# Moving all of a block's depthwise-conv work on VectorE to the block's end in a joint attention kernel

## The chip, the cores and the metric

The kernel runs on one core of one Trainium2 chip. The time is the device time of one execution in microseconds (us); the time of a kernel is the median of its runs. The five engines of a core each work through their own list of instructions in order and meet through semaphores: TensorE (PE in the profile: matmuls and transposes; PEld are its weight loads), VectorE (DVE), ScalarE (ACT), GpSimd (POOL) and SyncE (SP), the last two mostly issuing DMAs here.

## The reference, cut to what matters

One decoder layer for 1024 prompt tokens and 32 sample tokens (8 requests of 4). It has two feed-forward half steps, and between them a token mix that is part attention, part causal depthwise convolution, then one output projection:

```python
def token_mix(n, prm, q_pos, attend, conv_hist):
    z = n @ prm['w_in']
...
    att = attend(q_nope, q_pe, ckv, kpe)
    v = u[..., :CONV_CH] * jax.nn.sigmoid(u[..., CONV_CH:])
    v_ext = jnp.concatenate([conv_hist, v], axis=1)
    c = lax.conv_general_dilated(v_ext, prm['conv_w'][:, None, :], window_strides=(1,),
                                 padding='VALID', dimension_numbers=('NWC', 'WIO', 'NWC'),
                                 feature_group_count=CONV_CH) + prm['conv_b']
    c = jax.nn.silu(layernorm(c, prm['g_cn'], prm['b_cn']))
    out = jnp.concatenate([att, c], axis=-1) @ prm['w_o']
```

The prompt attention is causal over blocks of 128 queries, with 8 heads; the sample attention reads 2048 cached positions per request through a page table. The convolution has 512 channels and 31 taps and needs nothing of the attention. The softmax of one block of one head is a row maximum, an exponential with a row sum, a reciprocal, and a scaling of the probabilities.

## The kernel before, in words

The stages follow one another: first feed-forward (about the first 40% of the time), input projection with the gates, the joint attention, output projection, second feed-forward, the per-layer embedding. The feed-forwards are long runs of matmuls. The change touches the joint attention alone, from about 1010 us to about 1325 us of the span.

**Work of the joint attention.** The 8 heads go in 4 pairs, the 1024 queries in 8 blocks of 128, which gives 32 steps (`STEPS`), 8 to a pair. Block i of a pair has scores that are (i+1)*128 wide: 128, 256, and so on to 1024. In this text a block is named by that width. Beside the prompt's blocks, every step carries one or two slots of the sample attention (`SLOTS_AT`): S scores a tile of the cache, N the new keys and the maximum, T, U and V transpose and multiply the probabilities, W and O finish. Pairs 0 and 2 carry the S slots and end with N; pairs 1 and 3 carry the V slots and end with W and O. The cache tiles (`tT` for S, `tN` for V) come by DMA into two buffers each; a load is issued when the tile two slots back has been used.

**Order on the engines.** It is written out by hand, one list to an engine, each looping over the steps s. In step s:

- TensorE: scores of block s+1, head 0 (lines 646 and 648); transposes of block s, head 0 (660); scores of s+1, head 1; the first slot; values of s-1 (671); transposes of s, head 1; further slots.
- ScalarE: exponentials of s+1, head 0 (1139, two instructions: the activation and the read of its accumulator); copies of the transposes (1150); exponentials of s+1, head 1; the high part of the values (1165); copies for the slots; scaling of s+1, head 1 (1159).
- VectorE: the loop at lines 1777 to 1804, below.

Scores of block s+2, head 0 wait until the exponentials of s+1, head 0 have read the bank. Where a pair ends, the projections for the next pair (564, 579) run on TensorE between the last blocks.

**VectorE's loop.** `peak(s, hh)` (line 1725) is the row maximum of block s for one head of the pair: it waits for the scores and releases the exponentials. `inverse` (1731) is the reciprocal of the row sum: it waits for the exponentials. `scale_first` is the reciprocal and the scaling of head 0 (1738); the reciprocal of head 1 lets ScalarE scale that head. `low_av` (1744) is the low part of the values. The convolution is spread over the steps: there are 4 chunks of 128 channels with 31 taps each, 124 taps, each an instruction over 128x1024 elements (1714; the first tap of a chunk is 1717). `convolve(n)` takes the next n taps from a list; between taps stand the sample tokens' products (1686, `windows`) and sums (1695, 1697), which are taken when the list comes to them. How many taps a step takes is set by

```python
TAPS_AT = (2, 2, 3, 3, 3, 4, 4, 10)
```

so that the steps that prepare blocks 256, 384, 512, 640, 768, 896 and 1024 take 2, 2, 3, 3, 3, 4 and 4 taps, and the last step of a pair takes 10. In the first seven steps of a pair, one tap stands between the maximum and the reciprocal of each head, and the rest behind the slot's maximum (1753).

Of the kernel before, what the change touches and what calls it, by code (L numbers as in the profile page):

```python
# [99 lines left out]
def block_of(s):  # L100
    return divmod(s, QB)
# [49 lines left out]
def program(nc, wstream, pairw, wpe_d, wn_d, ukT_d, xT, hist, gains, trig, ident_d, tri_d, smask_d, cache,  # L151
# [1196 lines left out]
    def _(ve):  # L1348
# [333 lines left out]
        def sample_products(c):  # L1682

            first = vs[:, c, :, 0:DEC_T]
            w = gain[:, W_CONV + c * TAPS:W_CONV + (c + 1) * TAPS].rearrange("p (a b x) -> p a b x", a=1, b=1)
            step.hit(nc.vector.tensor_tensor(windows[:, :, :, :],
                                             bass.AP(tensor=first.tensor, offset=first.offset,
                                                     ap=list(first.ap) + [[1, TAPS]]),
                                             w.broadcast_to([P, DEC_B, DEC_T, TAPS]), ALU.mult))

        def sample_sums(c):

            acc = cacc[:, c, SEQ:ROWS]
            step.sync()
            step.hit(nc.vector.reduce_sum(acc.rearrange("p (b t) -> p b t", b=DEC_B), windows[:, :, :, :], AX.X))
            step.sync()
            step.hit(nc.vector.tensor_scalar(acc, acc, gain[:, B_CONV + c:B_CONV + c + 1], None, ALU.add))

        def convolve(n):

            while n and taps:
                c, x = taps.pop(0)
                if x == "products":
                    sample_products(c)
                    continue
                if x == "sums":
                    sample_sums(c)
                    continue
                n -= 1
                acc, src = cacc[:, c, 0:SEQ], vext[:, c, x:x + SEQ]  # L1710
                w = gain[:, W_CONV + c * TAPS + x:W_CONV + c * TAPS + x + 1]
                if x:
                    ve.wait_ge(dve_step, written[c])
                    step.hit(nc.vector.scalar_tensor_tensor(out=acc, in0=src, scalar=w, in1=acc, op0=ALU.mult,  # L1714
                                                            op1=ALU.add))
                else:
                    step.hit(nc.vector.tensor_scalar(acc, src, w, gain[:, B_CONV + c:B_CONV + c + 1], ALU.mult, ALU.add))
                written[c] = step.n

        def peak(s, hh):  # L1720

            p, i = block_of(s)
            u = 2 * s + hh
            ve.wait_ge(s_ready, u + 1)
            nc.vector.reduce_max(stat[:, 4 + u % 4:5 + u % 4], psf[:, 1024 * hh:1024 * hh + (i + 1) * P], AX.X,  # L1725
                                 negate=True).then_inc(s_max, 1)

        def inverse(s, hh):
            u = 2 * s + hh
            ve.wait_ge(s_exp, u + 1)  # L1730
            return nc.vector.reciprocal(stat[:, 12 + u % 4:13 + u % 4], stat[:, 8 + u % 4:9 + u % 4])

        def scale_first(s):
            p, i = block_of(s)
            w, u = (i + 1) * P, 2 * s
            step.hit(inverse(s, 0))
            step.sync()
            nc.vector.tensor_scalar(pr[:, s % 2, 0, 0:w], pr[:, s % 2, 0, 0:w], stat[:, 12 + u % 4:13 + u % 4], None,
                                    ALU.mult).then_inc(p_norm[0], 1)

        def low_av(s):
            p, i = block_of(s)
            ve.wait_ge(av_hi, s + 1)
            nc.vector.tensor_tensor(n_lo[:, p, i * P:(i + 1) * P], ps[:, 6, 0:P],
                                    n_hi[:, p, i * P:(i + 1) * P].bitcast(f32), ALU.subtract).then_inc(av_lo, 1)

        def sample_step(op, g, c):

            if op in "NO":
                ve.wait_ge(b_ready, B_ORDER.index((op, g, c)) + 1)  # L1750
            if op == "S":
                ve.wait_ge(s_copied, TILES * g + c + 1)
                step.hit(nc.vector.reduce_max(stat2[:, c:c + 1], SS[:, c * TOK:(c + 1) * TOK], AX.X))
            if op == "N":
                nc.vector.tensor_tensor(SS[:, PAST:PAST + NEW], ps[:, 7, TOK:TOK + NEW], smask[:, g, :], ALU.add)                    .then_inc(n_masked, 1)
                ve.wait_ge(n_masked, g + 1)
                step.hit(nc.vector.reduce_max(stat2[:, TILES:TILES + 1], SS[:, PAST:PAST + NEW], AX.X))
                step.sync()
                nc.vector.reduce_max(stat2[:, 9:10], stat2[:, 0:TILES + 1], AX.X, negate=True).then_inc(ss_max, 1)
            if op == "W":  # L1760
                ve.wait_ge(a_ready, g + 1)
                step.hit(nc.vector.reduce_sum(stat2[:, 14:15], stat2[:, 10:14], AX.X))
                step.sync()
                step.hit(nc.vector.reciprocal(stat2[:, 15:16], stat2[:, 14:15]))
                step.sync()
                nc.vector.tensor_scalar(olat[:, :], ps[:, 7, 0:KV_RANK], stat2[:, 15:16], None, ALU.mult)                    .then_inc(olat_ready, 1)
            if op == "O":
                nc.vector.tensor_copy(olatT[:, :, g, :], ps[:, 7, TOK:2 * TOK].rearrange("p (c n) -> p c n", c=VC))                    .then_inc(ot_done, 1)
# [8 lines left out]
        for s in range(STEPS):  # L1777
            p, i = block_of(s)
            ends = i == QB - 1
            slots = SLOTS_AT[s]  # L1780
            more = TAPS_AT[i]
            if not ends:
                peak(s + 1, 0)
                convolve(1)
                scale_first(s + 1)
                peak(s + 1, 1)
                convolve(1)
                inverse(s + 1, 1).then_inc(s_recip, 1)
                more -= 2
            if i:  # L1790
                low_av(s - 1)
            for op in slots[0]:
                sample_step(*op)
            convolve(more)
            for slot in slots[1:]:
                for op in slot:
                    sample_step(*op)
            if ends:
                low_av(s)
            if ends and p < PAIRS - 1:  # L1800
                peak(s + 1, 0)
                peak(s + 1, 1)
                scale_first(s + 1)
                inverse(s + 1, 1).then_inc(s_recip, 1)
# [249 lines left out]
```

## Time and profile before

| | us |
|---|---|
| median of 3 runs (2348.46 to 2354.15) | 2348.98 |
| the profiled execution | 2356.53 |
| its span on the chip | 2354.9 |
| TensorE busy, share of the span | 2225.7, 95% |
| VectorE busy, share of the span | 1228.1, 52% |
| ScalarE busy, share of the span | 641.2, 27% |

A share of busy time is a mean over stages with different limits, so a stage is read by itself: the table of windows gives busy time and the granted TensorE clock (1.00 is full speed) of a stretch, the timeline gives the instructions of an engine in order with the idle time before each and what ended it, and the chain of waits gives what was last to be ready at each point.

### The profile page before, as it was taken

How to read it: one execution, taken by the hardware profiler on the slowest of the kernel's cores; microseconds unless marked ns; L12 is line 12 of the kernel's file. 1: busy time of each engine (PE TensorE's matmuls, PEld its weight loads, DVE VectorE, ACT ScalarE, POOL GpSimd, SP SyncE). 2: the span in 40 equal slices, each digit the busy share in tenths (PEclk: the TensorE clock that was granted, in tenths of full speed). 3: DMA queues.
4: the chain of work that ended last, by engine and by line, in shares of the span. 5: the costliest groups of instructions: out<-in, count | busy, mean ns of one | idle time of the engine just before them, and what ended most of it. 6: DMA issues, size and time to landing. Idle time of an engine off the chain costs nothing.

```text
span 2354.9 us, 35810 instructions
## 1 busy us (share of the span) xinstructions
PE 2225.7 (95%) x14198; PEld 2114.0 (90%) x14198; DVE 1228.1 (52%) x1832; ACT 641.2 (27%) x1060; POOL 86.8 (4%) x154
## 2 busy tenths in 40 slices
PE   6999999999999899968888799999999999999896
PEld 6999999999999899845556599999999999999896
DVE  6544344444445754247887745544344444445846
ACT  5211111111112323135555523211111111113523
POOL 0000000000000000021332000000000000000000
PEclk9999999999999999978999999999999999999998
DMA  4111111111111331082553311111111111111202
GB/s 150 45 45 36 53 36 53 53 45 45 36 49 40 103 99 71 13 143 70 149 158 115 121 45 55 45 46 36 53 36 53 53 44 45 36 47 43 74 26 74
DMA packets 62824, 149.39 MB, mean 63 GB/s; under 512 B 12177, under 2 KB 34146, under 8 KB 62482
## 3 DMA queue, kind: packets, MB, share of 16 engines
q1 hardware_dynamic: 53330, 121.13, 16.8%
q0 software_dynamic: 8176, 25.54, 3.9%
q10 hardware_dynamic: 1232, 1.54, 0.2%
q8 instruction: 58, 0.95, 0.2%
q14 instruction: 28, 0.23, 0.0%
HBM read 137.76 MB, written 10.42 MB: 63 GB/s over the span
## 4 chain that ended last, share of the span: by engine, by line
PE 82%; DVE 10%; ACT 4%; DMA 2%; issue 1%; SPq 1%; POOLq 0%; POOL 0%; ACTq 0%; DVEq 0%
PE ps L476 25%; PE ps L478 25%; PE ps L477 25%; DVE cacc L1714 2%; PE ps L564 2%; PE ps L646 1%; DVE stat L1725 1%; DMA tT<-in_cacheT 1%; PE ps L671 1%; PE ps L842 1%; ACT pr L1139 1%; DMA raw<-in_wstream 1%; DVE rstd L1370 1%; PE ps L702 1%; ACT sq L908 1%
## 5 line engine op out<-in xcount | busy, mean ns | idle before, releaser
L476 PE MATMUL ps<-n_hi,wlo 128*128 128x352 f32 x2832 | 925.3, 327 | 26.5 <-DVE wlo L1353 10.9
L478 PE MATMUL ps<-n_hi,whi 128*128 128x352 f32 x2832 | 915.8, 323 | 0.0
L477 PE MATMUL ps<-n_lo,whi 128*128 128x352 f32 x2832 | 914.4, 323 | 0.0
L476 PEld LDWEIGHTS ps<-n_hi,wlo 128*128 128x128 f32 x2832 | 536.1, 189 | 30.6 <-DVE wlo L1353 11.8
L477 PEld LDWEIGHTS ps<-n_lo,whi 128*128 128x128 f32 x2832 | 537.5, 190 | 2.1
L478 PEld LDWEIGHTS ps<-n_hi,whi 128*128 128x128 f32 x2832 | 537.4, 190 | 0.0
L1418 DVE TENSOR_TENSOR gu<-ps,rstd 128x704 f32<-128x704 f32 x132 | 117.7, 892 | 506.3 <-PE ps L478 506.2
L476 PE MATMUL ps<-hid_hi,wlo 128*128 128x352 f32 x1104 | 361.2, 327 | 18.1 <-DVE h L1400 18.0
L941 ACT ACTIVATE gu<-gu 128x352 f32<-128x352 f32 x132 | 65.9, 499 | 1104.4 <-DVE gu L1418 1104.3
L478 PE MATMUL ps<-hid_hi,whi 128*128 128x352 f32 x1104 | 356.9, 323 | 0.0
L477 PE MATMUL ps<-hid_lo,whi 128*128 128x352 f32 x1104 | 356.1, 323 | 0.0
L1400 DVE SCALAR_TENSOR_TENSOR h<-ps,h 128x352 f32<-128x352 f32 x552 | 274.1, 522 | 150.8 <-PE ps L478 149.7
L476 PEld LDWEIGHTS ps<-hid_hi,wlo 128*128 128x128 f32 x1104 | 208.6, 189 | 22.9 <-DVE h L1400 19.7
L1353 DVE TENSOR_TENSOR wlo<-raw,whi 128x1024 fp32r<-128x1024 f32 x164 | 198.3, 1221 | 48.8 <-ACT whi L901 48.8
L477 PEld LDWEIGHTS ps<-hid_lo,whi 128*128 128x128 f32 x1104 | 209.6, 190 | 0.1
L478 PEld LDWEIGHTS ps<-hid_hi,whi 128*128 128x128 f32 x1104 | 208.9, 189 | 0.0
L901 ACT ACTIVATE whi<-raw 128x1024 fp32r<-128x1024 f32 x164 | 167.4, 1047 | 47.1 <-PE ps L478 23.5
L1714 DVE SCALAR_TENSOR_TENSOR cacc<-vext,gain,cacc 128x1024 f32<-128x1024 f32 x120 | 149.7, 1278 | 0.0
L1428 DVE TENSOR_TENSOR hid_lo<-gu,hid_hi 128x352 fp32r<-128x352 f32 x132 | 69.4, 526 | 74.7 <-ACT hid_hi L946 74.7
L1425 DVE TENSOR_TENSOR gu<-gu 128x352 f32<-128x352 f32 x132 | 69.4, 526 | 73.5 <-ACT gu L941 73.5
L946 ACT ACTIVATE hid_hi<-gu 128x352 fp32r<-128x352 f32 x132 | 66.0, 500 | 79.3 <-DVE gu L1425 79.3
L646 PE MATMUL ps<-k,q 96*128 96x512 f32 (+3 forms) x192 | 77.9, 516 | 2.3 <-ACT pr L1139 2.3
(170 smaller groups left out, 1346.3 us busy)
## 6 DMA issues: line engine op xcount, KB each, us to landing
raw<-in_wstream SPq DMA_DIRECT2D x167, 512.0 KB, 3.6
tT<-in_cacheT POOLq DMA_DIRECT2D x64, 144.0 KB, 3.3
tT<-in_cacheT SPq DMA_DIRECT2D x64, 144.0 KB, 3.4
tN<-in_cache SPq DMA_DIRECT2D x64, 128.0 KB, 2.9
tN<-in_cache POOLq DMA_DIRECT2D x64, 128.0 KB, 3.1
hsave<-h POOLq DMA_DIRECT2D x3, 1408.0 KB, 5.9
h<-hsave SPq DMA_DIRECT2D x3, 1408.0 KB, 11.6
h<-in_xT SPq DMA_DIRECT2D x2, 1408.0 KB, 9.4
```

Source lines behind the costliest of these rows:

```text
L476: nc.tensor.matmul(out, w_l, x_h, start=first, stop=False)
L477: nc.tensor.matmul(out, w_h, x_l, start=False, stop=False)
L478: return nc.tensor.matmul(out, w_h, x_h, start=False, stop=last)
L646: nc.tensor.matmul(psf[:, hh * 1024 + c:hh * 1024 + e], q[:, hh, i * P:(i + 1) * P], k[:, hh, c:e], start=True, stop=(e < w))
L901: nc.scalar.activation(whi[ring][:, :], raw[n % RAW][:, :], ACT.Copy).then_inc(w_hi, 1)
L946: nc.scalar.activation(hid_hi[:, f, rows(r)], gu[:, t % 2, 1, :], ACT.Copy).then_inc(hid_high, 1)
L1353: nc.vector.tensor_tensor(wlo[ring][:, :], raw[n % RAW][:, :], whi[ring][:, :].bitcast(f32), ALU.subtract)\
L1400: nc.vector.scalar_tensor_tensor(out=h[:, o, rows(r)], in0=ps[:, 4 + y % 4, 0:RB], scalar=factor, in1=h[:, o, rows(r)], op0=ALU.mult, op1= ...
L1418: nc.vector.tensor_tensor(gu[:, t % 2, :, :], ps[:, b:b + 2, 0:RB], rstd[:, t // 2:t // 2 + 1, :].broadcast_to([P, 2, RB]), ALU.mult)\
L1425: nc.vector.tensor_tensor(gu[:, t % 2, 1, :], gu[:, t % 2, 1, :], gu[:, t % 2, 0, :], ALU.mult)\
L1428: nc.vector.tensor_tensor(hid_lo[:, f, rows(r)], gu[:, t % 2, 1, :], hid_hi[:, f, rows(r)].bitcast(f32), ALU.subtract).then_inc(hid_ready, 1)
L1714: step.hit(nc.vector.scalar_tensor_tensor(out=acc, in0=src, scalar=w, in1=acc, op0=ALU.mult, op1=ALU.add))
```

## The change

VectorE no longer puts a tap between a maximum and its reciprocal. All taps of a step stand behind the slot's maximum, at the end of the step. The number of taps per step and the order of the taps stay as they are; no instruction is added or left out, and no other engine's list changes.

```diff
             more = TAPS_AT[i]
             if not ends:
                 peak(s + 1, 0)
-                convolve(1)
                 scale_first(s + 1)
                 peak(s + 1, 1)
-                convolve(1)
                 inverse(s + 1, 1).then_inc(s_recip, 1)
-                more -= 2
             if i:
                 low_av(s - 1)
             for op in slots[0]:
                 sample_step(*op)
             convolve(more)
```

Two places on VectorE show it. The first is the step that prepares block 1024 of pair 0 (`stat` holds maxima and sums, `ps` the scores, `pr` the probabilities, `cacc` the convolution's sums, `SS` the sample scores). Before:

```order
L1725 TENSOR_REDUCE stat<-ps 128x1
L1714 SCALAR_TENSOR_TENSOR cacc<-vext,gain,cacc 128x1024
L1731 RECIPROCAL stat<-stat 128x1
L1738 TENSOR_SCALAR pr<-pr,stat 128x1024
L1725 TENSOR_REDUCE stat<-ps 128x1
L1714 SCALAR_TENSOR_TENSOR cacc<-vext,gain,cacc 128x1024
L1731 RECIPROCAL stat<-stat 128x1
L1744 TENSOR_TENSOR n_lo<-ps,n_hi 128x128
L1753 TENSOR_REDUCE stat<-SS 128x1
L1714 SCALAR_TENSOR_TENSOR cacc<-vext,gain,cacc 128x1024 x2
L1755 TENSOR_TENSOR SS<-ps,smask 128x32
```

After:

```order
L1725 TENSOR_REDUCE stat<-ps 128x1
L1731 RECIPROCAL stat<-stat 128x1
L1738 TENSOR_SCALAR pr<-pr,stat 128x1024
L1725 TENSOR_REDUCE stat<-ps 128x1
L1731 RECIPROCAL stat<-stat 128x1
L1744 TENSOR_TENSOR n_lo<-ps,n_hi 128x128
L1753 TENSOR_REDUCE stat<-SS 128x1
L1714 SCALAR_TENSOR_TENSOR cacc<-vext,gain,cacc 128x1024 x4
L1755 TENSOR_TENSOR SS<-ps,smask 128x32
```

Both taps left the places between a maximum and its reciprocal, and four taps in a row now stand ahead of the N slot's first instruction (1755).

The second place is the step that prepares block 256 of pair 1, up to the first maximum of block 384. Before:

```order
L1725 TENSOR_REDUCE stat<-ps 128x1
L1714 SCALAR_TENSOR_TENSOR cacc<-vext,gain,cacc 128x1024
L1731 RECIPROCAL stat<-stat 128x1
L1738 TENSOR_SCALAR pr<-pr,stat 128x256
L1725 TENSOR_REDUCE stat<-ps 128x1
L1714 SCALAR_TENSOR_TENSOR cacc<-vext,gain,cacc 128x1024
L1731 RECIPROCAL stat<-stat 128x1
L1725 TENSOR_REDUCE stat<-ps 128x1
```

After:

```order
L1725 TENSOR_REDUCE stat<-ps 128x1
L1731 RECIPROCAL stat<-stat 128x1
L1738 TENSOR_SCALAR pr<-pr,stat 128x256
L1725 TENSOR_REDUCE stat<-ps 128x1
L1731 RECIPROCAL stat<-stat 128x1
L1714 SCALAR_TENSOR_TENSOR cacc<-vext,gain,cacc 128x1024 x2
L1725 TENSOR_REDUCE stat<-ps 128x1
```

The step's two taps now stand together ahead of the next block's first maximum.

## Rows read from the trace of the kernel before

**Rows 1.** The page, part 1: busy us, share of the span, instructions of each engine.

```profile
PE 2225.7 (95%) x14198; PEld 2114.0 (90%) x14198; DVE 1228.1 (52%) x1832; ACT 641.2 (27%) x1060; POOL 86.8 (4%) x154
```

**Rows 2.** Windows: stretch, us, busy of PE, PEld, DVE, ACT, POOL; PEclk; DMA share; GB/s.

```profile
1025.00:1325.00 300.00, 252.61 (x2116) 168.42 (x2117) 239.47 (x349) 153.09 (x367) 71.94 (x126) 0.92 0.46 135
...
1078.53:1088.17 9.64, 4.08 (x51) 3.12 (x47) 9.33 (x15) 5.63 (x12) 3.38 (x5) 0.74 0.38 110
...
1155.61:1165.47 9.86, 8.07 (x77) 5.06 (x75) 9.59 (x12) 6.30 (x13) 4.83 (x7) 1.00 0.55 157
```

**Rows 3.** Chain of waits, joint attention: start us, us, engine, tile, line.

```profile
1079.77 1.22 ACT pr L1139 x2
...
1085.23 2.39 DVE cacc L1714 x2
1088.17 2.96 ACT SS L1176 x8
...
1092.35 3.19 PE ps L671 x28
...
1166.51 1.70 PE ps L671 x28
1169.17 11.96 DVE cacc L1714 x10
```

**Rows 4.** Timeline, VectorE, pair 0: up to block 640 (two rows), blocks 896, 1024.

```profile
1046.84 0.42 DVE L1753 TENSOR_REDUCE stat<-SS 128x1 f32<-128x256 f32 x1 [2.49 <-ACT SS L1171]
...
1049.26 0.82 DVE L1725 TENSOR_REDUCE stat<-ps 128x1 f32<-128x640 f32 x1 [2.00 <-PE ps L648]
...
1068.04 1.28 DVE L1714 SCALAR_TENSOR_TENSOR cacc<-vext,gain,cacc 128x1024 f32<-128x1024 f32 x1
1069.29 0.16 DVE L1731 RECIPROCAL stat<-stat 128x1 f32<-128x1 f32 x1
...
1079.66 1.27 DVE L1714 SCALAR_TENSOR_TENSOR cacc<-vext,gain,cacc 128x1024 f32<-128x1024 f32 x1
...
1081.01 0.16 DVE L1731 RECIPROCAL stat<-stat 128x1 f32<-128x1 f32 x1
```

**Rows 5.** Timeline, VectorE, pair 1, blocks 640, 768 and 896.

```profile
1133.66 0.82 DVE L1725 TENSOR_REDUCE stat<-ps 128x1 f32<-128x640 f32 x1 [6.96 <-PE ps L648]
1134.40 1.28 DVE L1714 SCALAR_TENSOR_TENSOR cacc<-vext,gain,cacc 128x1024 f32<-128x1024 f32 x1
...
1140.06 0.96 DVE L1725 TENSOR_REDUCE stat<-ps 128x1 f32<-128x768 f32 x1 [0.30 <-PE ps L648]
...
1143.72 1.27 DVE L1714 SCALAR_TENSOR_TENSOR cacc<-vext,gain,cacc 128x1024 f32<-128x1024 f32 x1
...
1147.42 1.09 DVE L1725 TENSOR_REDUCE stat<-ps 128x1 f32<-128x896 f32 x1 [0.91 <-PE ps L648]
```

**Rows 6.** Timeline, ScalarE, pair 1: the accumulator reads behind those two taps' starts.

```profile
1135.21 0.19 ACT L1139 ACTIVATION_READ_ACCUMULATOR pr<-ps,stat 128x1 f32 x1
...
1144.64 0.19 ACT L1139 ACTIVATION_READ_ACCUMULATOR pr<-ps,stat 128x1 f32 x1
```

**Rows 7.** Timeline, VectorE, pair 2, blocks 512 and 640.

```profile
1198.82 0.29 DVE L1744 TENSOR_TENSOR n_lo<-ps,n_hi 128x128 fp32r<-128x128 f32 x1 [1.13 <-ACT n_hi L1165]
...
1202.46 0.42 DVE L1753 TENSOR_REDUCE stat<-SS 128x1 f32<-128x256 f32 x1 [1.76 <-ACT SS L1171]
1203.52 0.82 DVE L1725 TENSOR_REDUCE stat<-ps 128x1 f32<-128x640 f32 x1 [0.64 <-PE ps L648]
...
1208.74 0.29 DVE L1744 TENSOR_TENSOR n_lo<-ps,n_hi 128x128 fp32r<-128x128 f32 x1 [0.54 <-ACT n_hi L1165]
```

**Rows 8.** Timeline, VectorE, pair 3, the first maximum of block 640.

```profile
1277.71 0.82 DVE L1725 TENSOR_REDUCE stat<-ps 128x1 f32<-128x640 f32 x1 [3.51 <-PE ps L648]
```

**Rows 9.** Waits of VectorE, 1025 to 1325 us: us in total, times, longest.

```profile
DVE stat L1731 <- ACT pr L1139: 1.0, 3, 0.3
```

## The prediction

> **What bounds the kernel now.** I read the page's busy shares first: TensorE is busy 95% of the span and VectorE 52% [rows 1], so over the whole kernel the order on VectorE should hardly matter. The change lies in one stage, though, and there the table of windows says something else: from 1025 to 1325 us VectorE is busy 239.47 of 300 us, and in single wide blocks nearly always, 9.33 of 9.64 us and 9.59 of 9.86 us [rows 2]. In those 300 us it is idle for 60.5 us. Next I read the chain of waits in this stage. It runs through VectorE and ScalarE where blocks are wide (an exponential of 1.22 us, two taps of 2.39 us together), from the taps at the end of pair 0 straight into the sample softmax at 1088.17 us, and in pair 1 into ten taps of 11.96 us [rows 3]. In the narrow blocks it runs through DMA and TensorE; there the timeline shows VectorE waiting, for example 6.96 us ahead of block 640's first maximum in pair 1 [rows 5]. So a delay of VectorE in wide blocks moves the end, and one in narrow blocks is first taken up by waits. Last I read the two timelines around a maximum, for what a tap between maximum and reciprocal costs and hides.
>
> **The change, part by part.** Two taps in each of 28 steps move, 56 of the 124. Nothing is added, and VectorE's busy time stays. What a tap takes on the path is 2.39/2 = 1.195 us [rows 3].
>
> *What the tap covered.* While it ran, ScalarE did the exponentials for which the reciprocal waits. From the start of the tap to the reciprocal it is 1.25 us at width 896 and 1.35 us at 1024 [rows 4]: the tap was over by then, the exponential ended the wait, so the reciprocal comes no sooner without the tap. At 640 and 768 the accumulator read ends at 1135.40 and 1144.83 us, 1.00 and 1.11 us after the tap began [rows 5, 6]; there the tap held the reciprocal up by 0.195 and 0.085 us. The steps between these are 0.11 per 128 columns; carried down, the cover at 512, 384 and 256 is about 0.89, 0.78 and 0.67 us (an estimate from these rows).
>
> *What it costs now.* Without the tap VectorE stands idle for that time, twice in a step, and the tap is done at the end of the step, ahead of the next block's first maximum. Where VectorE sets the pace, a step grows by twice the cover, or by two whole taps where the exponential was the longer: 2.4 us at 1024 and 896, 2.2 at 768, 2.0 at 640, and 1.8, 1.6 and 1.3 at the narrow widths, 4.7 us for those three together. Queued behind the taps is the next first maximum; ScalarE's exponentials wait for it, TensorE's scores of the block after wait for those to free the bank, and at a pair's end the N slot or the W slot waits instead. The sample products and sums move with the taps; they are neither more nor fewer.
>
> *Where waits take it up.* Narrow blocks first. Pair 0: block 256's taps now stand behind the first cache tile's maximum, but of the rest (384 and 512: 3.4 us) 2.49 and 2.00 us of waiting [rows 4] take all. Pair 1: 6.96 us of waiting [rows 5] take all 4.7. Pair 2: 1.13 + 1.76 + 0.64 = 3.5 us [rows 7], 1.2 left over. Pair 3: 3.51 us [rows 8], 1.2 left over. Then the wide blocks. Pair 0 has no wait that takes anything up: 2.0 + 2.2 + 2.4 + 2.4 = 9.0 us. In pair 1 waits of 0.30 and 0.91 us stand ahead of blocks 768 and 896 [rows 5] and come off: 9.0 - 1.2 = 7.8. Pair 2 has 0.54 us [rows 7]: 1.2 + 9.0 - 0.5 = 9.7. Pair 3 repeats the pattern of pair 1: 1.2 + 7.8 = 9.0. At a pair's end nothing is given back, because the next things in line (sample softmax, ten taps [rows 3]) all hang on VectorE's list; the cache loads of the next pair are issued as its tiles are used, so they shift along.
>
> *The sum.* 9.0 + 7.8 + 9.7 + 9.0 = 35.5 us. The profiled execution took 2356.53 us and would take 2392.0; its median sibling took 2348.98, 7.5 us less, and on that scale the result is 2384.5, say 2385.
>
> *Bounds of what isn't shown.* No row has a step without a tap in the middle. At the low end only the two widest blocks pay, where the exponential was already the longer: 16 taps x 1.195 = 19 us, 2368. At the high end no wait takes anything up: 4 x (4.7 + 9.0) = 55 us, 2404. I take 35.5, nearer to what the rows say block by block. A gain from this part is not excluded either, see the third rival.
>
> *The clock.* TensorE does the same work in longer blocks. In the block-1024 stretch of pair 0 it was busy 4.08 of 9.64 us and the granted clock was 0.74; in pair 1 it was busy 8.07 of 9.86 us at 1.00 [rows 2]. With 2.4 us more, the latter becomes 8.07 of 12.3 us, between the two and nearer to the second; so I take the clock as unchanged and the sum stays. The Trainium skill's page "TensorE: Matmul & The Clock Gate" (section "What's actually happening") has it that half speed is the default and that recent activity releases it, which speaks against the change: by that rule the thinned blocks could fall to the lower level, and the time would be that of the second rival.
>
> **The rivals.** *First: the waits take up more.* Blocks 640 and 768 are tied to TensorE's scores as well (waits of 0.30 and 0.91 us [rows 5]), so they may cost nothing, and the two widest pay alone: +19 us, 2368. Against it: pairs 0 and 2 show no such wait there.
>
> *Second: the lower clock in pairs 1 to 3.* The values ahead of the last taps took 3.19 us at the end of pair 0 and 1.70 us at that of pair 1 [rows 3]: 1.5 us more in each of pairs 1 and 3, 3 us. If the whole block-1024 step ran at 1.2 instead of 2.4 GHz, its 8.07 us of TensorE work [rows 2] would be 16.1 us, 3.9 more than VectorE's 12.3, in three pairs 12 us. Together 2385 + 15 = 2400. For it speaks the 0.74 in pair 0; against it that 1.00 held in pair 1.
>
> *Third, on the other side: TensorE sets the pace, and earlier scaling feeds it.* Without the tap the reciprocals come 0.195 us sooner at 640, and 0.3, 0.4 and 0.5 us at 512, 384 and 256, two in a step, four pairs: 8 x 1.4 = 11 us of gain on the way maximum, exponential, scaling, transposes. The wide blocks cost nothing if VectorE waits more than two taps, 2.4 us, for scores ahead of each maximum: 2338. That wait decides. For it: waits of 3.51 and 6.96 us before block 640. Against: 0.30 and 0.91 us farther on, and VectorE 9.59 of 9.86 us busy in the widest block [rows 2].
>
> *Fourth: no change.* The 60.5 us of idle time in the stage [rows 2] exceed 35.5; if they could shift to where they are needed, the time would stay at 2349. Against it: the idle time lies ahead of the wide blocks and at pair ends, not in them.
>
> **How the numbers follow.** A measurement of this kernel can tell about 0.3%, 7 us, from no change. The forecast gets 0.71, the first rival 0.12, the second 0.08, the third 0.04, the fourth 0.05. Slower by over 0.3% is then 0.71 + 0.12 + 0.08 = 0.91, within it 0.05, faster 0.04. The range from 2366 to 2398 holds the forecast's case (with some of its 35.5 us mis-sized by a third to either side) and the first rival; it leaves out the second, third and fourth, 0.17, and a little of the tails.
>
> **What would show it.** Right: VectorE's list in wide blocks shows idle time ahead of each reciprocal, ended by ScalarE's exponential, of about 1.0 us at 640 to 1.35 us at 1024, where the stage before had 1.0 us of it in all [rows 9]; VectorE's busy time in the stage is unchanged and its idle time is larger by some 36 us; the step from first maximum to first maximum at 896 and 1024 is 2.4 us longer in every pair; the time from block 256 to block 640 in pair 1 is as before; the stages ahead of and behind the joint attention keep their length. Wrong: steps at 896 or 1024 as long as before (the first maximum waiting for scores, third rival), a granted clock well under 1.00 in pairs 1 to 3 (second), or blocks 640 and 768 no longer than before (first).

## The result, and the profile after

The changed kernel takes 2388.26 us (median of 4 runs, 2386.3 to 2390.62) against 2349.93 us for the kernel before on the same chip: a ratio of 1.0162, with a 95% interval from 1.015 to 1.0174, or 38.3 us more. Forecast were 2385 us and 35.5 us more. (Further down each time stands against runs of the kernel before on the same chip; these differ between chips by up to 7 us.)

First the busy times, part 1 of the page of the changed kernel, as in [rows 1]:

```profile
PE 2226.9 (93%) x14198; PEld 2112.7 (89%) x14198; DVE 1231.5 (52%) x1832; ACT 639.6 (27%) x1060; POOL 87.4 (4%) x154
```

Nothing shows here: the same instructions, the same busy times within 4 us. So the 38 us are waiting. The windows tell where. The stretch is the joint attention from the maximum behind pair 0's first long wait for sample scores (1753) to the end of VectorE's loop. Columns as in [rows 2]. The kernel before:

```profile
1028.63:1324.45 295.82, 249.01 (x2090) 166.52 (x2089) 238.91 (x348) 152.67 (x366) 71.94 (x126) 0.92 0.46 137
```

The changed kernel: the same stretch, block 1024 of pair 0, block 1024 of pair 1, and the end of pair 1:

```profile
1021.53:1355.09 333.56, 255.86 (x2090) 170.66 (x2089) 243.92 (x351) 151.83 (x366) 72.60 (x126) 0.90 0.41 122
1079.06:1091.06 12.00, 4.22 (x39) 3.34 (x39) 9.35 (x15) 5.63 (x11) 1.61 (x3) 0.62 0.27 77
1161.66:1173.05 11.39, 5.86 (x67) 3.73 (x65) 8.74 (x14) 6.57 (x13) 4.46 (x6) 1.00 0.35 105
1173.05:1178.12 5.07, 4.44 (x37) 3.97 (x38) 1.02 (x3) 0.40 (x2) 0.00 (x0) 0.66 0.02 3
```

The stage grew by 333.56 - 295.82 = 37.74 us. VectorE's idle time in it grew from 56.91 to 89.64 us, by 32.7; the other 5.0 us are busy time. Of these, 1.5 us are the two taps of pair 0's block 256, which now stand behind the stretch's first mark. Another part is overlap: a tap in the middle began 0.08 us before the maximum ahead of it had ended [rows 5], and such time counts once. In block 1024 of pair 0 VectorE was busy 9.33 of 9.64 us [rows 2] and is now busy 9.35 of 12.00: the same work, 2.3 us more of waiting. What it waits for is in the waits of VectorE, 1020 to 1365 us, of the changed kernel (us in total, times, longest):

```profile
DVE stat L1731 <- ACT pr L1139: 53.4, 57, 1.3
DVE n_lo L1744 <- ACT n_hi L1165: 24.8, 7, 7.8
DVE stat L1753 <- ACT SS L1171: 11.8, 1, 11.8
DVE stat L1725 <- PE ps L648: 9.7, 5, 3.1
```

The last of these lines in the kernel before, over the same stretch:

```profile
DVE stat L1725 <- PE ps L648: 26.6, 12, 7.0
```

The first line is the change: the reciprocal's wait for the exponential, 1.0 us in three pieces before [rows 9], is now 53.4 us in 57 pieces: those three, and one for each moved tap but the first two, which lie ahead of 1020 us. The last line is what paid for a part of it: the maxima's waits for scores fell from 26.6 us to 9.7. VectorE's timeline shows one such place close up, block 1024 of pair 0 (start us, us, instruction, in brackets the idle time before it and what ended it), then blocks 640 and 896 of pair 1:

```profile
1079.06 1.21 DVE L1725 TENSOR_REDUCE stat<-ps 128x1 f32<-128x1024 f32 x1
1081.55 0.16 DVE L1731 RECIPROCAL stat<-stat 128x1 f32<-128x1 f32 x1 [1.27 <-ACT pr L1139]
...
1084.90 0.16 DVE L1731 RECIPROCAL stat<-stat 128x1 f32<-128x1 f32 x1 [1.27 <-ACT pr L1139]
...
1085.68 4.87 DVE L1714 SCALAR_TENSOR_TENSOR cacc<-vext,gain,cacc 128x1024 f32<-128x1024 f32 x4
1090.46 0.18 DVE L1755 TENSOR_TENSOR SS<-ps,smask 128x32 f32<-128x32 f32 x1
...
1134.32 0.82 DVE L1725 TENSOR_REDUCE stat<-ps 128x1 f32<-128x640 f32 x1
1136.09 0.16 DVE L1731 RECIPROCAL stat<-stat 128x1 f32<-128x1 f32 x1 [0.95 <-ACT pr L1139]
...
1153.45 0.16 DVE L1731 RECIPROCAL stat<-stat 128x1 f32<-128x1 f32 x1 [1.17 <-ACT pr L1139]
...
1161.66 1.22 DVE L1725 TENSOR_REDUCE stat<-ps 128x1 f32<-128x1024 f32 x1
```

Where a tap stood in [rows 4], 1.27 us of idle time stands, and the tap runs later, four in a row ahead of the N slot (1755). The maxima of 640 and 1024 in pair 1 have no wait ahead of them: VectorE sets the pace, where block 640's waited 6.96 us before [rows 5].

The chain of waits of the changed kernel, the ends of pairs 0, 1 and 3, beside [rows 3]:

```profile
1085.77 4.78 DVE cacc L1714 x4
...
1091.10 2.96 ACT SS L1176 x8
...
1095.28 3.19 PE ps L671 x28
...
1167.97 4.78 DVE cacc L1714 x4
...
1174.09 3.16 PE ps L671 x28
...
1178.21 11.95 DVE cacc L1714 x10
...
1338.91 2.91 PE ps L671 x28
```

Four taps, 4.78 us, stand on the path where two stood. The values (671) at the end of pair 1 take 3.16 us and not 1.70: a part that the forecast left out of its sum.

Stretch by stretch, between the starts of first maxima (1725) in VectorE's timelines (the first one from the S maximum, the last one to the end of the loop):

| stretch | before | after | more | forecast |
|---|---|---|---|---|
| pair 0, to block 640 | 20.63 | 20.69 | +0.1 | 0 |
| pair 0, 640 to pair 1's 128 | 58.99 | 68.97 | +10.0 | 9.0 |
| pair 1, 128 to 640 | 25.41 | 23.13 | -2.3 | 0 |
| pair 1, 640 to pair 2's 128 | 47.58 | 55.96 | +8.4 | 7.8 |
| pair 2, 128 to 640 | 22.28 | 23.70 | +1.4 | 1.2 |
| pair 2, 640 to pair 3's 128 | 52.57 | 61.79 | +9.2 | 8.5 |
| pair 3, 128 to 640 | 21.62 | 23.13 | +1.5 | 1.2 |
| pair 3, 640 to the end | 46.74 | 56.19 | +9.5 | 7.8 |
| sum | 295.82 | 333.56 | +37.7 | 35.5 |

The two profiled executions, 2356.53 and 2386.3 us, differ by only 29.8 us, mostly because the first mark comes 7.1 us earlier in the profile after (1021.53, not 1028.63 us). Of this, 4.7 us lie ahead of any moved tap (block 256's first maximum at 1005.60, not 1010.29 us), and 2.4 us in the first wait for sample scores, 11.76 us and not 14.16. That wait was 11.35 us with the taps of block 256 in their old place too (in the run with five taps at block 512, below), so I put both down to the spread between executions.

### The profile page after: what moved, and what is told of

It reads as the page before. It is cut to its first block, busy times and chain, and to the rows that moved or that the text cites. A ratio compares the mean times of both kernels' runs of the same rounds, so it can differ in the third digit from the quotient of the medians.

```text
span 2384.6 us, 35810 instructions
## 1 busy us (share of the span) xinstructions
PE 2226.9 (93%) x14198; PEld 2112.7 (89%) x14198; DVE 1231.5 (52%) x1832; ACT 639.6 (27%) x1060; POOL 87.4 (4%) x154
## 4 chain that ended last, share of the span: by engine, by line
PE 79%; DVE 13%; ACT 5%; DMA 2%; issue 1%; SPq 1%; POOLq 0%; ACTq 0%; POOL 0%; DVEq 0%
PE ps L476 25%; PE ps L478 24%; PE ps L477 24%; DVE cacc L1714 5%; PE ps L564 2%; ACT pr L1139 2%; DVE stat L1725 1%; PE ps L671 1%; PE ps L842 1%; DMA tT<-in_cacheT 1%; DMA raw<-in_wstream 1%; DVE rstd L1370 1%; DVE pr L1738 1%; ACT sq L908 1%; DVE n L1378 1%
## 5 line engine op out<-in xcount | busy, mean ns | idle before, releaser
L476 PE MATMUL ps<-n_hi,wlo 128*128 128x352 f32 x2832 | 923.9, 326 | 26.6 <-DVE wlo L1353 10.8
```

The source lines that it names most:

```text
L476: nc.tensor.matmul(out, w_l, x_h, start=first, stop=False)
```

## The experiments

My theory: a tap between maximum and reciprocal costs nothing, because it runs while VectorE has to wait for ScalarE's exponential; in wide blocks VectorE paces the stage, so a moved tap costs its cover, and in narrow blocks other waits take it up. The rivals are those of the prediction, and for the end of pairs the clock.

**Narrow blocks alone.** The taps leave the middle only in the steps that prepare 256, 384 and 512.

```diff
-                convolve(1)
+                convolve(1 if i >= 3 else 0)
...
-                convolve(1)
+                convolve(1 if i >= 3 else 0)
...
-                more -= 2
+                more -= 2 if i >= 3 else 0
```

> Taps stand at the step's end only in the steps that prepare blocks 256, 384 and 512; in the wide blocks (640 to 1024) they stay between maximum and reciprocal as before. My theory: the waits ahead of block 640 take up nearly all of it, 1.2 us left over in each of pairs 2 and 3, so +2.4 us on the kernel before (0 to +4). Every moved tap pays, whatever waits there are: 4 x 4.7 = +19 us. Earlier scaling helps where TensorE sets the pace: -5 to -9 us.

Measured: 2359.33 against 2357.08 us, ratio 1.001 (1.0 to 1.0019), so 0 to 4.5 us more. 24 of the 56 moved taps cost next to nothing, as the table above has it for pairs 2 and 3.

**Wide blocks alone.** The same edit with `i < 3` in place of `i >= 3`: taps leave the middle at 640, 768, 896 and 1024.

> Taps stand at the step's end only in the steps that prepare blocks 640, 768, 896 and 1024. My theory: nearly the whole loss is here, +33 to +36 us on the kernel before. If only the two widest blocks pay: +19 us. If the loss were spread evenly over the 56 moved taps: 32/56 of 38 = +22 us.

Measured: 2395.77 against 2357.08 us, 1.0167 (1.0148 to 1.0186), 35 to 44 us more, which overlaps the 33 to 36 expected. In the profiled execution the stage, by the marks above, grew by 34.6 us of the changed kernel's 37.7: nearly the whole cost of the change sits in these 32 taps. The first maxima show it block by block; the table gives the time from one to the next in VectorE's timelines:

| pair 1 | before | narrow alone | wide alone | head 0 alone | taps left out | after |
|---|---|---|---|---|---|---|
| 640 to 768 | 6.40 | 6.57 | 8.17 | 7.02 | 6.20 | 8.17 |
| 768 to 896 | 7.36 | 7.36 | 8.72 | 7.52 | 7.32 | 8.71 |
| 896 to 1024 | 8.19 | 8.18 | 10.45 | 9.25 | 8.19 | 10.46 |

(The middle columns belong to this experiment and its neighbours.) Blocks 640 and 768 pay too, +1.77 and +1.36 us, so the first rival falls.

**Head 0 alone.** The tap of head 0 moves to the step's end, that of head 1 stays.

```diff
                 peak(s + 1, 0)
-                convolve(1)
                 scale_first(s + 1)
                 peak(s + 1, 1)
                 convolve(1)
                 inverse(s + 1, 1).then_inc(s_recip, 1)
-                more -= 2
+                more -= 1
```

> In every step only the tap ahead of head 0's reciprocal goes to the end; the one ahead of head 1's stays. My theory: each head's exponential leaves VectorE idle for as long as it takes, so about half of the loss, +15 to +19 us on the kernel before. If only the later reciprocal's place matters: about 0. If head 0's place alone matters, because its scaling is on VectorE too: +33 us or more.

Measured: 2378.11 against 2357.08 us, 1.0088 (1.0072 to 1.0103), 17 to 24 us more. That is about half of the whole, and not the less than half that I had worked out; the interval holds 17 to 19 of the 15 to 19 us expected. In the profiled execution, the fastest of the four, the stage grew by 15.1 us. The waits of VectorE in this kernel, 1020 to 1365 us:

```profile
DVE stat L1731 <- ACT pr L1139: 27.3, 30, 1.3
```

Half the taps gone, half the waits come up. In the table above the steps at 640 and 768 grow by only 0.62 and 0.16 us: the waits for scores of 0.30 and 0.91 us [rows 5] take up a part of what the first moved tap costs (at 768 most of it), and the second pays in full, 1.15 and 1.19 us more in the changed kernel.

**The middle taps of wide blocks left out.** The order of the kernel before, but the two middle taps of the steps that prepare 640 to 1024 are taken off the list and not computed.

```diff
+        def drop(n):
+
+            while n:
+                x = next(j for j, tap in enumerate(taps) if isinstance(tap[1], int) and tap[1])
+                taps.pop(x)
+                n -= 1
...
-                convolve(1)
+                convolve(1 if i < 3 else 0)
...
-                convolve(1)
+                convolve(1 if i < 3 else 0)
...
+                drop(2 if i >= 3 else 0)
```

> In the wide blocks the two taps between maximum and reciprocal are left out altogether and not made up for at the step's end: 32 of the 124 taps of the prompt's convolution are not computed. My theory: at 896 and 1024 those taps cost the kernel before nothing, since the exponential took longer, and at 768 and 640 some 0.09 and 0.2 us each; so taking 32 taps of 1.195 us (38 us of VectorE work) away brings only 0 to 3 us on the kernel before. If VectorE's busy time were what counts in the wide blocks: -38 us. If the earlier scaling mattered to TensorE: -5 us or more.

Measured: 2359.5 against 2357.08 us, 1.0003 (0.9993 to 1.0013). 32 taps less, some 38 us of VectorE's work, and no gain. The window of the stage (same marks, the first 0.08 us late), then the waits of VectorE (lines stand 7 lower here: 1738 is the reciprocal, 1732 the maximum), then block 896 of pair 1:

```profile
1031.40:1329.23 297.83, 249.91 (x2090) 167.07 (x2088) 202.64 (x317) 152.35 (x366) 72.02 (x126) 0.92 0.47 136
```

```profile
DVE stat L1738 <- ACT pr L1139: 36.6, 35, 1.3
DVE stat L1732 <- PE ps L648: 27.8, 13, 6.3
```

```profile
1149.56 1.09 DVE L1732 TENSOR_REDUCE stat<-ps 128x1 f32<-128x896 f32 x1 [0.91 <-PE ps L648]
1151.82 0.16 DVE L1738 RECIPROCAL stat<-stat 128x1 f32<-128x1 f32 x1 [1.17 <-ACT pr L1139]
...
1154.87 0.16 DVE L1738 RECIPROCAL stat<-stat 128x1 f32<-128x1 f32 x1 [1.17 <-ACT pr L1139]
```

VectorE's busy time fell from 238.91 to 202.64 us, the stage stayed (297.83 against 295.82 us), and 36.6 us of waiting for the exponential stand where the taps stood. In pair 1 the waits for scores are still there (0.91 us ahead of block 896) and could hold the pace by themselves. In pair 0 no such wait stands ahead of blocks 768 to 1024, and there too the steps from 768 and 896 to the next first maximum kept their length: 9.32 and 11.48 us, before 9.37 and 11.49. In the kernel before these taps were free. That settles the theory from the other side: the change doesn't add work, it takes work out of waits that come up anyway.

**More taps where there are waits.** If taps are free inside a wait, the kernel before has waits left: those ahead of block 640 in all pairs [rows 4, 5, 7, 8], and those ahead of `n_lo` (1744) at pair ends. Two taps go from the last step to the step that prepares block 512:

```diff
-TAPS_AT = (2, 2, 3, 3, 3, 4, 4, 10)
+TAPS_AT = (2, 2, 5, 3, 3, 4, 4, 8)
```

> The kernel before, with two taps of each pair moved from the last step, where ten stand on the path, to the end of the step that prepares block 512, behind which VectorE waits: taps per step 2, 2, 5, 3, 3, 4, 4, 8. My theory: a tap is free where VectorE waits, so the narrow block costs nothing and pairs 1 and 3 gain two taps each at their end (in pairs 0 and 2 TensorE's projections end last): -4.8 us on the kernel before (-3 to -6). If a tap costs the same wherever it stands outside the wide blocks' middle: 0.

Measured: 2346.29 against 2350.24 us, 0.9983 (0.9973 to 0.9993): 4 us less. Then two more taps of the last step, in pairs 1 and 3, go into the wait ahead of `low_av`:

```diff
                 more -= 2
+            elif p % 2:
+                convolve(2)
+                more -= 2
             if i:
                 low_av(s - 1)
```

> As e5, and in the last step of pairs 1 and 3 two of the eight taps stand ahead of the low part of the values, where VectorE waits 2.59 us for ScalarE. My theory: two more taps hidden, fully in pair 3; in pair 1 the next pair's scores end last by then, so little more there: -7 us on the kernel before (-5 to -9). If nothing is hidden there: as e5.

Measured: 2344.1 against 2350.24 us, 0.9969 (0.9957 to 0.9981), 6 us less. VectorE at the end of pair 1, kernel before, then this one:

```profile
1168.55 0.29 DVE L1744 TENSOR_TENSOR n_lo<-ps,n_hi 128x128 fp32r<-128x128 f32 x1 [2.59 <-ACT n_hi L1165]
```

```profile
1157.67 2.47 DVE L1714 SCALAR_TENSOR_TENSOR cacc<-vext,gain,cacc 128x1024 f32<-128x1024 f32 x2
1160.34 0.29 DVE L1744 TENSOR_TENSOR n_lo<-ps,n_hi 128x128 fp32r<-128x128 f32 x1 [0.20 <-ACT n_hi L1165]
```

Two taps of 2.47 us took the place of a wait of 2.59 us, of which 0.20 is left. It is the change of this case turned round.

**Taps behind the slot.** On top of the taps of `TAPS_AT` above, in the step that prepares block 1024 the last two taps stand behind the second slot, so that the sample softmax of pairs 0 and 2 starts sooner.

```diff
-            convolve(more)
+            if i != 6:
+                convolve(more)
             for slot in slots[1:]:
                 for op in slot:
                     sample_step(*op)
+            if i == 6:
+                convolve(more)
```

> The kernel before with taps per step 2, 2, 5, 3, 3, 4, 4, 8 as in e5, and in the step that prepares block 1024 the last two taps stand behind the N or W slot instead of ahead of it. My theory: at each pair's end the path runs through those two taps into the slot, and behind the slot VectorE waits 7.8 us (pairs 0 and 2) or 2.6 us (pairs 1 and 3) for the values, which covers them; so 2.4 us less in every pair than e5: -13 us on the kernel before (-10 to -16). If the slot isn't on the path in pairs 0 and 2: -8 to -9 us.

Measured: 2344.22 against 2352.13 us, 0.9969 (0.9957 to 0.9981): 8 us less, not 13. VectorE at the end of pairs 0 and 1:

```profile
1075.68 2.47 DVE L1714 SCALAR_TENSOR_TENSOR cacc<-vext,gain,cacc 128x1024 f32<-128x1024 f32 x2
1083.98 0.29 DVE L1744 TENSOR_TENSOR n_lo<-ps,n_hi 128x128 fp32r<-128x128 f32 x1 [5.83 <-ACT n_hi L1165]
...
1151.41 0.16 DVE L1762 TENSOR_REDUCE stat<-stat 128x1 f32<-128x4 f32 x1 [1.04 <-PE ps L740]
```

In pair 1 the tap's place ahead of the W slot had been covering something as well: without it VectorE waits 1.04 us for TensorE there. In pair 0 a wait of 5.83 us is left. From the first maximum of block 1024 to that of the next pair's 128 it takes 26.73 us in pair 0 and 21.99 in pair 1, where the kernel with five taps at block 512 took 28.19 and 23.25: 1.5 and 1.3 us less, not the 2.4 expected. This kernel and the one before it are the fastest here; the latter takes 2344.1 us where the changed kernel, run beside it, takes 2389.91, 1.9% less.

**The clock at pair ends.** In the changed kernel the values at the end of pairs 1 and 3 run at a lower clock. I took it to follow TensorE's idle time just before, and filled that: first with the transposes of block 896 done three times in pairs 1 and 3.

```diff
-                for j in range(c, min(i + 1, c + 4)):
+                for j in (3 if p % 2 and i == 6 else 1) * list(range(c, min(i + 1, c + 4))):
```

> The changed kernel, with TensorE doing the transposes of block 896 three times in pairs 1 and 3 (the result is the same), some 4 us more TensorE work beside each widest block. The theory that part of the loss is the lower clock: with a fuller TensorE the values ahead of the last taps in pairs 1 and 3 take 1.70 us again instead of 3.16 and 2.91, so up to 2.7 us less than the changed kernel although more is computed. If the clock there doesn't hang on how busy TensorE was: the values stay at about 3 us and the time is the same or longer.

> The changed kernel itself, on the same chip as the three beside it: +36 to +40 us on the kernel before.

Measured: 2388.97 us with the fill and 2389.91 us for the changed kernel beside it, both against 2350.24 us. TensorE at the end of pair 1, with the fill:

```profile
1176.97 0.41 PE L726 MATMUL ps<-ident,olat 128*128 128x128 f32 x2 [3.05 <-DVE olat L1766]
1177.31 3.00 PE L671 MATMUL ps<-PT,V 128*64 128x128 f32 x28
```

A miss: the fill lay too early, the idle time ahead of 726 was still 3.05 us, and the values still took 3.00 us. So the fill went to block 1024, head 0, four times over:

```diff
-                for j in range(c, min(i + 1, c + 4)):
+                for j in (4 if p % 2 and i == 7 and not hh else 1) * list(range(c, min(i + 1, c + 4))):
```

> The changed kernel, with TensorE doing the transposes of block 1024, head 0, four times in pairs 1 and 3 (the result is the same), some 3.3 us more TensorE work just where it waits, beside the four taps ahead of the W slot. The theory that the lower clock there comes from that wait: the values behind it take 1.70 us in both pairs, and the time is some 2.6 us less than the changed kernel, about +36 us on the kernel before. If the clock doesn't follow that wait: values at about 3 us, time as the changed kernel or longer, +38 to +40 us.

Measured: 2389.89 against 2352.13 us, 1.0159 (1.0146 to 1.0172). TensorE at the end of pair 1, the changed kernel, then with the late fill:

```profile
1168.88 1.09 PE L660 MATMUL ps<-ident,pr 128*128 128x128 f32 x8
1173.68 0.41 PE L726 MATMUL ps<-ident,olat 128*128 128x128 f32 x2 [3.71 <-DVE olat L1766]
1174.02 3.21 PE L671 MATMUL ps<-PT,V 128*64 128x128 f32 x28
```

```profile
1174.78 3.71 PE L660 MATMUL ps<-ident,pr 128*128 128x128 f32 x32
1179.59 0.41 PE L726 MATMUL ps<-ident,olat 128*128 128x128 f32 x2 [1.09 <-DVE olat L1766]
1179.92 1.75 PE L671 MATMUL ps<-PT,V 128*64 128x128 f32 x28
```

With work up to 1.09 us ahead of 726 the 28 values take 1.75 us, and with 3.71 us of idle time 3.21. So what TensorE does in this place decides the clock behind it. The fill both shortens the idle time and adds work, and which of the two counts isn't shown. The worth of it is seen in the rows and not in the time: from the first maximum of block 1024 to the end of the pair it is 27.16 and 27.39 us in pairs 1 and 3, where the changed kernel had 28.62 and 28.86, 1.5 us less in each. In that execution VectorE waited 2.00 us for scores ahead of block 640 of pair 2, where the changed kernel has no wait, and the ratio of 1.0159 can't be told from the 1.0158 (1.0143 to 1.0172) of the changed kernel beside the first fill.

## Why the prediction was right

**The tap is covered by the exponential.** Right, shown from both sides: out of the middle, 53.4 us of waiting come up; with the wide blocks' taps left out altogether, the time stays. The covers were sized well: 0.95 us of idle time at 640, 1.17 at 896 and 1.27 at 1024, where the forecast had 1.00 at 640 and, from the tap's start to the reciprocal, 1.25 and 1.35.

**Twice the cover in each wide block.** Right on the whole, but not in every pair, as the forecast had it. From block 896 to 1024 it is 2.50, 2.27, 3.17 and 2.26 us more in pairs 0 to 3, and from block 1024's first maximum to the slot's first instruction 2.40, 1.53, 1.97 and 2.39, forecast 2.4. In pairs 1 and 2 the scaling (1738) of block 1024 took 1.62 and 1.17 us before and 0.75 after, so those steps had been long already; in pair 2 the four taps behind block 896 now take 5.64 us, not 4.86 as in pairs 1 and 3. Why these instructions took longer isn't shown. The waits for scores came off as worked out: block 768 of pair 1 grew by 1.35 us, 2.2 less the 0.91. Block 640 of pair 0 was mis-sized: it grew by 2.73 us, not by 2.0.

**Waits take up the narrow blocks.** Right, with the 1.2 us left over in pairs 2 and 3 (1.4 and 1.5 measured). In pair 1 this stretch even got 2.3 us shorter, which was no part of the sum. There the granted clock was 0.88 in the profile before and 1.00 after. With the narrow taps alone moved the stretch took 25.75 us at 0.89, and with the wide ones alone, whose narrow blocks have the order of before, 22.63 us at 1.00. So it isn't the narrow order that shortens it; the length goes with the clock. Nor does one idle time tell the cases apart: TensorE's longest wait there, for a cache tile, was 3.17 us before and 3.37 us with the wide taps alone moved. What lets the clock fall or not in that stretch stays open.

**The clock unchanged.** This step failed in part. In the block-1024 step of pair 1 the clock held at 1.00, as taken. At the ends of pairs 1 and 3 it did not: the values took 3.16 and 2.91 us on the path where both took 1.70 before, 1.5 and 1.2 us more. The second rival named this place and this price, and with it a further 12 us of whole block-1024 steps at the lower level. In pair 2 that step did fall, before and after:

```profile
1225.94:1236.00 10.06, 7.27 (x94) 4.71 (x92) 9.76 (x15) 5.63 (x11) 5.27 (x7) 1.00 0.51 151
```

```profile
1243.72:1255.71 11.99, 3.93 (x49) 2.98 (x45) 9.34 (x15) 5.63 (x11) 3.51 (x5) 0.73 0.28 87
```

It still grew by no more than 1.9 us, because VectorE's only idle time in it is for the exponentials: TensorE, at either level, isn't what it waits for. So the rival's 12 us didn't come: in pairs 1 and 3 the step held at 1.00, and in pair 2 the lower clock cost nothing that shows. The direction is that of the page "TensorE: Matmul & The Clock Gate" of the Trainium skill (section "What's actually happening"), by which half speed is the default and activity releases it. The trace agrees at the pair ends, where the 5.07 us behind 3.71 us of idle time were granted 0.66, and in pair 2's step; the block-1024 step of pair 1, with TensorE busy 5.86 of 11.39 us, kept 1.00.

**The other rivals.** The first (blocks 640 and 768 cost nothing) fell with the wide blocks alone. The third needed waits for scores ahead of the wide blocks' maxima of more than 2.4 us; in the changed kernel the only ones are 0.24 and 0.30 us, at block 640 of pair 0. The fourth came true for the narrow blocks alone, where waits took the taps up; the wide blocks had too little of them.

**The sum.** 37.7 us by the stage's marks and 38.3 by the medians, against 35.5. Of the 2.2 us missing, the lower clock at pair ends makes 2.7 and pair 0's wide blocks 1.0, and pair 1's narrow stretch takes 2.3 back; block 1024 of pairs 1 and 2 takes back 1.3 more, block 896 of pair 2 adds 0.8, and the rest is spread over all pairs. That the sum came so close is in part luck: the two largest of these misses are each larger than its whole error, and nearly cancel.

## What to carry to other kernels

An engine that is busy half of the time over a whole kernel can still pace a stage, and then what counts is where its independent work stands: between the instruction that releases another engine and the one that waits for the answer, work as long as the answer takes is free, and elsewhere on a path that this engine paces it costs its full length. Look for such pairs in the engine's own list, put one piece of spare work of about the right length into each, and compare the wait with the piece before you move two: where an engine waits for something else anyway, as in the narrow blocks here, the place doesn't matter. Leaving work out and seeing no gain is a cheap way to learn that it was covered.

## What was not expected of the hardware

At the end of pair 1 TensorE's granted clock was 1.00 through the block-1024 step and 0.66 in the 5.07 us behind it, after 3.71 us of idle time ahead of line 726; the same 28 matmuls took 3.21 us, near to twice their 1.75, so they ran at the lower of the two levels, 1.2 and not 2.4 GHz. An added 24 transposes of no use, placed in that idle time so that 1.09 us of it were left, brought the higher level back: the values took 1.75 us. In pair 2 the granted clock of the block-1024 step fell to 0.73 from 1.00, and it cost no time that shows.
